# End of the mixers' stage: work moved from VectorE to GpSimd and ScalarE, and the mLSTM output products ahead of the S5 gate

**Profiler page.** The page is one execution under the profiler, slowest core; times in us unless marked ns, Lnnn a source line. Parts: engine busy times, 40 slices in busy tenths (PEclk is TensorE's granted clock), DMA queues, the critical chain, the costliest instruction groups (busy, mean ns, idle before and its releaser), DMA issues. The chain is left out here.

```text
span 1691.2 us, 22978 instructions
## 1 busy us (share of the span) xinstructions
PE 1470.8 (87%) x8566; PEld 1205.5 (71%) x8566; DVE 1095.2 (65%) x1729; ACT 795.9 (47%) x1241; POOL 196.3 (12%) x152
## 2 busy tenths in 40 slices
PE   4988996969994998999989846999999999999960
PEld 3878886757672787987978715887778778788740
DVE  4324637788666754521663346889888988988947
ACT  4110004547782433411452204777777777777722
POOL 0000002110004310000000000112112112211104
PEclk9999999979995999999999966999999999999985
DMA  5112003123101402500701135999999999999938
GB/s 195 51 60 88 4 1 79 33 104 143 44 4 33 170 0 75 175 1 0 298 14 50 50 107 184 392 397 400 398 397 400 399 397 398 400 397 397 401 117 296
DMA packets 135983, 319.15 MB, mean 189 GB/s; under 512 B 8472, under 2 KB 26712, under 8 KB 135504
## 3 DMA queue, kind: packets, MB, share of 16 engines
q1 hardware_dynamic: 128160, 290.22, 46.0%
q0 software_dynamic: 7744, 27.86, 4.7%
HBM read 281.62 MB, written 35.85 MB: 188 GB/s over the span
## 5 line engine op out<-in xcount | busy, mean ns | idle before, releaser
L2612 DVE TENSOR_TENSOR gate_low<-raw_gate,gate_high 128x2048 fp32r<-128x2048 f32 x64 | 143.8, 2289 | 35.9 <-ACT gate_high L2571 35.9
L2612 DVE TENSOR_TENSOR down_low<-yT,down_high 128x2048 fp32r<-128x2048 f32 x64 | 143.8, 2288 | 34.1 <-ACT down_high L2571 34.1
L2571 ACT ACTIVATE down_high<-yT 128x2048 fp32r<-128x2048 f32 x64 | 119.1, 1909 | 84.4 <-DMA yT<-in_expert_w_down 84.4
L2571 ACT ACTIVATE gate_high<-raw_gate 128x2048 fp32r<-128x2048 f32 x64 | 119.0, 1908 | 70.3 <-DMA raw_gate<-in_expert_w_gu 39.6
L2612 DVE TENSOR_TENSOR up_low<-raw_up,up_high 128x2048 fp32r<-128x2048 f32 x64 | 143.6, 2286 | 1.5 <-ACT up_high L2571 1.5
L2571 ACT ACTIVATE up_high<-raw_up 128x2048 fp32r<-128x2048 f32 x64 | 119.0, 1908 | 22.5 <-DMA raw_up<-in_expert_w_gu 22.5
L96 PE MATMUL gate_bank<-gate_high,block_high 128*128 128x512 f32 x256 | 104.5, 408 | 14.7 <-DVE block_low L2618 14.7
L96 PE MATMUL down_bank<-down_high,hidden_high 128*128 128x512 f32 x256 | 103.5, 404 | 7.0 <-DVE down_low L2612 7.0
L96 PE MATMUL up_bank<-up_high,block_high 128*128 128x512 f32 x256 | 103.0, 402 | 0.0
L2558 POOL COPY block_index<-indices 128x1 uint32 (+1 forms) x32 | 46.6, 1455 | 476.2 <-PE turn_bank L2720 420.4
L98 PE MATMUL gate_bank<-gate_high,block_low 128*128 128x512 f32 x256 | 101.3, 396 | 0.0
(11 more groups left out here) (459 smaller groups left out, 3591.4 us busy)
## 6 DMA issues: line engine op xcount, KB each, us to landing
raw_gate<-in_expert_w_gu SPq DMA_DIRECT2D x32, 2048.0 KB, 11.8
raw_up<-in_expert_w_gu SPq DMA_DIRECT2D x32, 2048.0 KB, 11.0
yT<-in_expert_w_down SPq DMA_DIRECT2D x32, 2048.0 KB, 11.8
y_dram<-yT SPq DMA_DIRECT2D x32, 512.0 KB, 11.3
y_dram<-y_zero SPq DMA_DIRECT2D x1, 8192.0 KB, 34.0
mix_chunks<-in_w_in SPq DMA_DIRECT2D x3, 2048.0 KB, 7.9
mix_out_weights<-in_xattn_w_kv SPq DMA_DIRECT2D x6, 1024.0 KB, 6.0
yT<-in_x SPq DMA_DIRECT2D x8, 512.0 KB, 5.2
```

The costliest lines, as they stand in the source:

```text
L2571: act.activation(half_of(k.parts[part][0], half).bitcast(F32R), half_of(k.raw[part], half), ACT.Copy)\
L2612: dve.tensor_tensor(half_of(k.parts[part][1], half).bitcast(F32R), half_of(k.raw[part], half), half_of(k.parts[part][0], half), ALU.subtra ...
```

**Timings so far.**

| | before |
| --- | --- |
| median of 3 runs | 1694.58 us (1693.18 to 1695.19) |
| the profiled execution's own time | 1693.41 us |
| its span | 1691.2 us |
| TensorE (PE) busy | 1470.8 us, 87% |
| VectorE (DVE) busy | 1095.2 us, 65% |
| ScalarE (ACT) busy | 795.9 us, 47% |
| GpSimd (POOL) busy | 196.3 us, 12% |
| last instruction of the mixers' stage starts | 365.45 us, on DVE |
| first matmul of the attention stage | 367.33 us |

**Computes.**

```python
def mlstm_mixer(...):
    ...
    # in mlstm_chunkwise, per head and chunk of 64 tokens
    num = inter[..., None] * jnp.einsum('bhcld,bhcde->bhcle', q, c_prev) \
        + jnp.einsum('bhcls,bhcse->bhcle', w_intra, v)
    den = inter * jnp.einsum('bhcld,bhcd->bhcl', q, n_prev) + jnp.sum(w_intra, axis=-1)
    h = num / jnp.maximum(jnp.abs(den), jnp.exp(-m_t))[..., None]
    ...
    h = h * lax.rsqrt(jnp.mean(h * h, axis=-1, keepdims=True) + RMS_EPS)
    h = h.reshape(B, S, W) * norm_gain.astype(f32) + skip.astype(f32) * c.astype(f32)
    return (jax.nn.sigmoid(o_pre.astype(f32)) * h).astype(u.dtype)

def s5_mixer(...):
    ...
    z = jax.nn.gelu(y.reshape(B, S, W))
    out = z * jax.nn.sigmoid(z @ w_glu.astype(f32) + b_glu.astype(f32))
    return out.astype(u.dtype)

# in reference()
        y_s = rms_norm(y_s, s5_out_norm[l])
```

**Patch.**

- GpSimd takes over the product of the queries with the inter-chunk factors (`interB`), and the last product with the output gate (`yT`), in four pieces.
- ScalarE takes over the S5 squares with their sums, one instruction for each of the 8 columns, and the S5 scaling by the inverse norm, again one for each column. TensorE's last S5 transposes then wait for one column at a time.
- The mLSTM output products come before the S5 gate's (GLU) matmuls on TensorE, and the normalization of mLSTM behind them, with the last transposes, before or between the S5 steps on every engine.

```diff
 def mlstm / gpsimd
+        yield 36
+        pool.wait_ge(sem["pool"], 2)
+        pool.wait_ge(sem["inter_in"], 32)
+        pool.wait_ge(sem["qk_act"], 8)
+        pool.tensor_tensor(interB[:, :, :], mqT[:, :, :], interB[:, :, :], ALU.mult).then_inc(sem["qi"], 1)
+        yield 56
+        pool.wait_ge(sem["opened"], 1)
+        for g in range(4):
+            j, half = g // 2, slice((g % 2) * HALF, (g % 2 + 1) * HALF)
+            pool.wait_ge(sem["y"], 3 + g)
+            pool.tensor_tensor(k.yT[:, j, half], cT[:, j, half], k.oT[:, j, half], ALU.mult).then_inc(sem["mixed"], 1)
 def mlstm / scalar
-        yield 53
+        yield 45
         for g in range(8):   # copies of the output products, o_evac
...
-        yield 66
+        yield 53
         act.wait_ge(sem["h_done"], 4)
         act.activation(stat[:, 1, :], stat[:, 1, :], ACT.Sqrt).then_inc(sem["act"], 1)
 def mlstm / vector
-        yield 36
-        dve.wait_ge(sem["inter_in"], 32)
-        dve.wait_ge(sem["qk_act"], 8)
-        dve.tensor_tensor(interB[:, :, :], mqT[:, :, :], interB[:, :, :], ALU.mult).then_inc(sem["qi"], 1)
...
-        yield 62
+        yield 52
         dve.wait_ge(sem["o_evac"], 8)
...
-        yield 67
+        yield 54
         dve.wait_ge(sem["act"], 8)
...
-        yield 75
+        yield 55.6
         dve.wait_ge(sem["y"], 2)
-        dve.wait_ge(sem["opened"], 1)
         for g in range(4):
+            if g == 2:
+                yield 57.5
             j, half = g // 2, slice((g % 2) * HALF, (g % 2 + 1) * HALF)
             dve.wait_ge(sem["hT_done"], g + 1)
             dve.scalar_tensor_tensor(out=cT[:, j, half], in0=bank[g][:, :], scalar=V("m_gain", j), in1=cT[:, j, half],
                                      op0=ALU.mult, op1=ALU.add).then_inc(sem["y"], 1)
-            dve.wait_ge(sem["y"], 3 + 2 * g)
-            dve.tensor_tensor(k.yT[:, j, half], cT[:, j, half], k.oT[:, j, half], ALU.mult).then_inc(sem["y"], 1)
 def mlstm / tensor
-        yield 52
+        yield 44
         pe.wait_ge(sem["ew"], 5)      # output products
...
-        yield 75
+        yield 54.5
         pe.wait_ge(sem["h_done"], 5)  # last transposes
 def s5 / scalar
-        yield 48
+        yield 43.5
         for b in range(4):            # zT copies
...
-        yield 51
+        yield 53.5
         for b in range(4):            # Sigmoid
...
-        yield 59
-        act.wait_ge(sem["norm"], 2)
+        yield 55.5
+        act.wait_ge(sem["gated"], 1)
+        for t in range(S5_L):
+            act.activation(k.uP[:, t // 4, 3 + (t % 4) * 256:3 + (t % 4 + 1) * 256], z[:, t, :], ACT.Square,
+                           accum_out=stat[:, 0, t:t + 1]).then_inc(sem["norm"], 1)
+        yield 58
+        act.wait_ge(sem["norm"], S5_L + 1)
         act.activation(stat[:, 2, :], stat[:, 1, :], ACT.Sqrt).then_inc(sem["norm"], 1)
-        yield 65
+        yield 60
+        act.wait_ge(sem["inverse"], 1)
+        for t in range(S5_L):
+            act.activation(z[:, t, :], z[:, t, :], ACT.Copy, scale=stat[:, 3, t:t + 1]).then_inc(sem["bt"], 1)
+        yield 62
         for b in range(4):            # yT copies
 def s5 / vector
-        yield 50
+        yield 53
         for b in range(4):            # gate bias, L1269
...
-        sq = k.uP[:, :, 3:]
         dve.wait_ge(sem["gate_done"], 4)
-        tt(zf, zf, flat, ALU.mult)
-        zh = zf.rearrange("p (r x) -> p r x", r=2)
-        tt(sq, zh, zh, ALU.mult)
-        dve.tensor_reduce(stat[:, 0, :].rearrange("p (r t) -> p r t", r=2), sq.rearrange("p r (t h) -> p r t h", h=256),
-                          AX_X, ALU.add).then_inc(sem["norm"], 1)
-        dve.wait_ge(sem["norm"], 1)
+        dve.tensor_tensor(zf, zf, flat, ALU.mult).then_inc(sem["gated"], 1)
+        yield 57
+        dve.wait_ge(sem["norm"], S5_L)
         dve.tensor_scalar(stat[:, 1, :], stat[:, 0, :], 1.0 / 256, EPS, ALU.mult, ALU.add).then_inc(sem["norm"], 1)
-        yield 60
-        dve.wait_ge(sem["norm"], 3)
-        step(dve.reciprocal(stat[:, 3, :], stat[:, 2, :]))
-        dve.tensor_tensor(z, z, broadcast(stat[:, 3, :], 2, 256), ALU.mult).then_inc(sem["bt"], 1)
+        yield 59
+        dve.wait_ge(sem["norm"], S5_L + 2)
+        dve.reciprocal(stat[:, 3, :], stat[:, 2, :]).then_inc(sem["inverse"], 1)
 def s5 / tensor
-        yield 47
+        yield 43
         pe.wait_ge(sem["gelu"], 4)    # zT transposes
...
-        yield 64
-        pe.wait_ge(sem["bt"], 1)
+        yield 62
         for n in range(2):
             for t in range(S5_L):
+                if n == 0:
+                    pe.wait_ge(sem["bt"], t + 1)
```

More of the change, by code:

```diff
@@ L729, in mlstm @@
         "act gate pool conv silu qk qk_act kv kv_act kv_dve cols cols_dve s_done ew qi u_done u_evac states "
-        "o_done o_evac h_done hT_done y den opened masks spread rowed spread_back rows").split()}
+        "o_done o_evac h_done hT_done y den opened mixed masks spread rowed spread_back rows").split()}
     k.inputs_used = sem["kv"], sem["conv"]
@@ L1114, in s5 @@
         "par_in b_in glu_in toep zero chain table act pool bt bg_t bg ut_t ut km_done km xin_done "
-        "turned_in rec y_done gelu zt_done zt glu_done gate_done norm yt_done yt first_bias").split()}
+        "turned_in rec y_done gelu zt_done zt glu_done gate_done gated norm inverse yt_done yt first_bias").split()}
     k.toeplitz = sem["toep"]
```

**Outcome.** The kernel needs nearly the same time, 0.2% less.

| | before | after |
| --- | --- | --- |
| median of 20 runs | 1693.38 us | 1690.18 us |
| lowest to highest | 1691.97 to 1695.19 us | 1686.47 to 1693.06 us |
| span of the profiled execution | 1691.2 us | 1688.4 us |
| VectorE busy | 1095.2 us | 1085.9 us |
| ScalarE busy | 795.9 us | 803.8 us |

The ratio of the times is 0.998, with a 95% interval of 0.9973 to 0.9987: faster by 3.2 us, close to 0.2%, and clear of the noise.

A forecast was written before the change was run, and what follows sets the result against it. VectorE was taken to bound the stage; with the change ScalarE's chain ends it 1.6 us earlier, cut to 1.3 us of gain for possible GpSimd hold-ups weighed at one third: 1693.3 us, range 1690.6 to 1696.0.

The forecast's parts named there:

- VectorE bounds the stage before: Changed stage: VectorE hardly idle from the gated product at 336.23 us to its last instruction at 365.45 plus 0.69 us.
- five passes of 2.29 us taken off VectorE: Changed stage: VectorE loses five such passes, three after 336 us (squares, sum, scaling), and four products of 0.69 us.
- The order costs S5 about 6.8 us and fills VectorE's wait: Output products ahead of the gate start its matmuls and S5 about 6.8 us later; mLSTM's normalization fills VectorE's wait.
- ScalarE's columns carry the end: After the gated product at 350.8 us, ScalarE's squares, root, scalings and copies end the stage at 364.5 us.
- the term for the squares, table load and root: ScalarE, from 350.8 us: eight squares at an estimated 0.5 us each, a table load and the root, until 356.6 us.
- the forecast's 1.6 us of gain: Stage end at 364.5 us, 1.6 us before the old end; the removed passes alone would promise over 9 us.
- Products on GpSimd hold up VectorE: First delay falls into slack ahead of gelu; the last four push the reciprocal back up to 3 us; weighed one third.
- The feared end beyond the old one: Slower side: GpSimd's four products block VectorE's additions and reciprocal in turn; stage ends 1.3 us later, 1695.9 us total.

**Why the prediction was too cautious.**

**The main cause.** The stage is told here from TensorE's first transposes of gelu's result to the first matmul of attention. Its gain of 3.4 us needs the new order and the moved S5 squares together: these two alone bring 1.7 us of it, and on top of them the products on GpSimd and the scaling on ScalarE bring another 1.8 us. With the new order alone the stage took 44.8 us against 42.5 before; with the moves alone it took 44.2; with the order and only the S5 squares with their sum on ScalarE it took 40.9; with everything 39.1, each read from one trace. The changed kernel with only the squares and their sum put back on VectorE took 42.5, as long as before. S5 ends in a chain: gated product, squares with their sums, root, reciprocal, scaling, transposes, copies. The order puts mLSTM's normalization ahead of the gate's additions and S5 at the end. There the squares run on ScalarE (350.68 to 353.98 us) beside mLSTM's additions on VectorE; put back, the two stand in one row ahead of the reciprocal that S5 waits for.

**VectorE bounds the stage before: right.** From its gated product at 336.23 to 366.14 us it waited for 3.7 us in all (1.07, 0.29, 2.17 and 0.15), the longest of them in these lines of before:

```profile
344.44 0.20 DVE L1284 RECIPROCAL s_stat<-s_stat 128x8 f32<-128x8 f32 x1 [1.07 <-ACT s_stat L1179]
...
360.04 0.75 DVE L984 SCALAR_TENSOR_TENSOR mixers_ring<-mixer_bank,vec,mixers_ring 128x512 f32<-128x512 f32 x1 [2.17 <-PE mixer_bank L994]
```

One count beside it was wrong: the forecast had five passes of 2.29 us taken off VectorE. The change takes off four (query product, squares, sum, scaling); the sum of the forecast does not use the fifth.

**The order costs S5 about 6.8 us and fills VectorE's wait: right.** The gate's matmuls began 9.85 us behind the first transposes in place of 2.82, so 7.0 us later. The forecast had ScalarE's copies of mLSTM's output products done at 335, mLSTM's normalization at 343, S5's bias additions at 346, S5's gated product at 350.8; the trace of the changed kernel has 335.4, 343.5, 345.9 and 350.6. The work taken off VectorE therefore doesn't show as 9 us.

**ScalarE's columns carry the end: right, but mis-sized.** This is the step that failed: the term for the squares, table load and root. The forecast let the root end 5.8 us behind the gated product (350.8 to 356.6), with squares at an estimated 0.5 us each, 4.0 us for eight. Measured were 4.86 us (350.64 to 355.50): eight squares with their sums took 3.30 us, which is 0.7 of the 0.94 us too much, because a square starts 0.4 us behind the last and the 0.19 us for reading a sum overlaps the next. The remaining 0.24 us lies in the table load, the root and their gaps. The Trainium skill, page ScalarE: Activation LUTs, section What ACT_TABLE_LOAD costs, gives 186 ns plus 0.833 ns for each element of a row, and 93 ns more for each pointer operand. An estimate from these figures of the page, for 256 elements, is 399 ns and, with the scale as a pointer, 492 ns; this case's trace agrees, with 403 ns for a square and 495 ns for a scaling.

The other terms of the gap are smaller. The gated product ended 0.4 us earlier than forecast, once the 0.26 us between the two traces is taken off. The reciprocal ended 0.27 us behind the root instead of 0.6, and scalings and copies took 7.2 us instead of 7.3. With the 0.94 us of the root these make the 1.8 us by which the stage ended sooner than the forecast's 1.6 us of gain.

**Products on GpSimd hold up VectorE: right for one, too heavy for the others.** The forecast took 0.3 us off the gain for this. It doesn't follow from its own figures, as a third of up to 3 us is up to 1.0 us. The query product did hold a VectorE pass, which took 5.02 us in place of 0.69. Nothing was lost by it: ScalarE's gelu waited 5.26 us for TensorE in both kernels, and VectorE afterwards waited 8.67 us for the output products. The last four products held none of mLSTM's additions: the one that began at 352.22 us overlapped GpSimd's first product (351.47 to 352.74) and kept its 0.75 us, with one input in PSUM. Only a tiny S5 operation took 0.33 us in place of 0.17. Over the whole change these products gave 1.3 us: with them alone back on VectorE the stage took 40.4 us. The feared end beyond the old one did not come.

**The absolute time.** The forecast started from 1694.58 us, a median of three runs; 20 runs of the same kernel gave 1693.38. So 1.2 us of the 3.1 us between forecast (1693.3) and measurement (1690.18) lie in that start, and 1.9 us in the gain: 1.3 forecast, 3.2 measured. The measured time lies 0.4 us below the stated range, less than the error of the start, but the gain itself is more than twice the forecast's.

**What to carry to other kernels.**

Work taken off a busy engine paid here only where the next thing in its row was ready: the same moves made the stage 1.7 us longer under the old order, where GpSimd's slower products ended it, and 5.7 us shorter under the new one. Decide first which chain shall end the stage, then move what stands between its steps and leave beside it what doesn't. Price a short run of instructions by the distance between their starts, not by one's duration plus its side work; and to compare traces in which everything shifts, measure from an event that the change can't move on the critical engine.

**What the runs showed of the hardware.**

GpSimd and VectorE operations with both inputs in SBUF shut each other out whole, and either engine can be the one that waits. VectorE's timeline with the change, in the middle of the stage:

```profile
304.97 0.68 DVE L1213 TENSOR_TENSOR yT<-mix_out_weights,yT 128x512 f32<-128x512 f32 x1
305.57 2.60 DVE L1213 TENSOR_TENSOR uP<-mix_out_weights,yT 128x512 f32<-128x512 f32 x1
308.10 2.59 DVE L1213 TENSOR_TENSOR yT<-mix_out_weights,yT 128x512 f32<-128x512 f32 x1
310.61 5.02 DVE L1213 TENSOR_TENSOR uP<-mix_out_weights,yT 128x512 f32<-128x512 f32 x1
```

Four like operations with both inputs in SBUF: the first ran free, two were held by GpSimd's selects of 2.44 us, the last by its product of 4.84 us that began at 310.24. With the scaling back on VectorE it was GpSimd that was held, for 3.32 us in place of 1.27. Additions with one input in PSUM kept their 0.75 us beside GpSimd's products, and so did the reciprocal of 128x8, with 0.19 us; a multiply-and-add with constants of 128x8 was held, for 0.33 us and once 0.86 us. The Trainium skill, page SBUF — State Buffer, section Who interferes with whom, says that VectorE and GpSimd lock a shared pair of ports for a whole instruction, whoever comes first, and that a VectorE operation with at most one SBUF input outside the two-port modes stays clear of it. The traces agree for the operations with two inputs in SBUF, for those with one in PSUM and for the reciprocal; the held multiply-and-add has one input and fits only if it ran in a two-port mode, which no trace here names.

A GpSimd product of 128x2048 took 4.84 us here, 2.1 times VectorE's 2.29 us. Such a move paid where VectorE's row led straight to the end of the stage and nothing waited for the slower product: the last products gave 1.3 us. The query product gave nothing, as VectorE waited behind it in either case.
